# First mixer of a two-layer diffusion backbone: another order of Pool's gate folds and blocks, and of the first scores

**Trace summary.** One profiled execution on the slowest core, in us unless ns is written; L12 is line 12 of the kernel. 1 busy time (PEld: TensorE's weight loads), 2 busy tenths in 40 slices (PEclk: granted clock), 3 DMA queues, 4 the chain that ended last, 5 costly groups with the idle time before them and its releaser, 6 DMA issues.

```text
span 1279.2 us, 14373 instructions
## 1 busy us (share of the span) xinstructions
PE 1169.0 (91%) x4993; PEld 614.9 (48%) x4993; DVE 722.4 (56%) x1551; ACT 384.6 (30%) x838; POOL 238.5 (19%) x316
## 2 busy tenths in 40 slices
PE   6969999999898999899869899999999989899963
PEld 3546564444565445443225555556666434633321
DVE  0589875442643596631147884568886778651115
ACT  1423453224100103211133643535555210411111
POOL 5452220000100010104027010022234110010501
PEclk9989999999999999999989899999999989999997
DMA  9746303373873583799966332234445698199974
GB/s 380 280 151 227 116 1 132 132 213 137 351 269 115 185 325 138 319 418 424 379 254 232 134 123 76 95 128 133 154 130 173 209 403 353 54 407 425 423 285 148
DMA packets 76615, 288.70 MB, mean 226 GB/s; under 512 B 7662, under 2 KB 19150, under 8 KB 62590
## 3 DMA queue, kind: packets, MB, share of 16 engines
q1 hardware_dynamic: 42128, 185.35, 38.0%
q0 software_dynamic: 16992, 64.77, 13.6%
q10 hardware_dynamic: 17424, 37.67, 8.1%
HBM read 259.33 MB, written 28.43 MB: 225 GB/s over the span
## 4 chain that ended last, share of the span: by engine, by line
PE 64%; DVE 12%; DMA 9%; issue 7%; ACT 5%; POOL 1%; SPq 1%; ACTq 0%; POOLq 0%; DVEq 0%
PE bank L640 18%; PE bank L660 11%; PE bank L829 6%; DMA ring<-in_moe_gu 5%; PE bank L1058 4%; PE bank L1239 3%; PE bank L849 3%; DVE arena L2102 2%; DVE arena L2696 2%; PE bank L1094 2%; DVE arena L2127 2%; PE bank L933 2%; PE bank L1026 2%; PE bank L1086 1%; PE bank L1272 1%
## 5 line engine op out<-in xcount | busy, mean ns | idle before, releaser
L640 PE MATMUL bank<-hT,ring 128*128 128x384 f32 x896 | 301.9, 497 | 11.8 <-ACT arena L1692 5.2
L640 PEld LDWEIGHTS bank<-hT,ring 128*128 128x128 f32 x896 | 172.1, 194 | 133.1 <-issue 14.7
L660 PE MATMUL bank<-ring,arena 128*128 128x512 f32 (+1 forms) x512 | 175.6, 610 | 3.2 <-DVE arena L2291 3.2
L2102 DVE SCALAR_TENSOR_TENSOR arena<-arena 128x1024 f32<-128x1024 f32 x106 | 142.7, 1346 | 18.9 <-DMA arena<-in_ada_wT 11.3
L2127 DVE SCALAR_TENSOR_TENSOR arena<-arena,par 128x388 f32<-128x388 f32 x160 | 109.7, 689 | 59.1 <-ACT arena L1692 54.3
L660 PEld LDWEIGHTS bank<-ring,arena 128*128 128x128 f32 (+1 forms) x512 | 72.9, 195 | 96.2 <-issue 88.7
L829 PE MATMUL bank<-arena,hT 128*64 128x512 f32 (+2 forms) x384 | 99.5, 595 | 0.6 <-issue 0.6
L1239 PE MATMUL bank<-hT,ring 128*128 128x384 f32 x256 | 97.2, 505 | 0.8 <-ACT arena L1692 0.8
L1619 POOL TENSOR_TENSOR arena<-arena 128x192 f32<-128x192 f32 x64 | 42.7, 697 | 208.9 <-PE bank L1272 154.1
L1492 POOL DMA_DIRECT2D arena<-in_ada_wT x74 | 39.6, 538 | 201.1 <-DVE arena L2102 193.8
L2768 DVE TENSOR_TENSOR arena<-arena 128x1024 f32<-128x1024 f32 x32 | 41.9, 1310 | 35.3 <-ACT arena L1992 35.3
(11 more groups left out here) (426 smaller groups left out, 1622.8 us busy)
## 6 DMA issues: line engine op xcount, KB each, us to landing
arena<-in_moe_gu SPq DMA_DIRECT2D x50, 1024.0 KB, 18.2
arena<-in_ada_wT POOLq DMA_DIRECT2D x74, 512.0 KB, 6.9
arena<-in_moe_dn SPq DMA_DIRECT2D x28, 1024.0 KB, 16.7
ring<-in_b_w_in SPq DMA_DIRECT2D x40, 512.0 KB, 3.5
ring<-in_a_w_in SPq DMA_DIRECT2D x32, 512.0 KB, 7.4
ring<-in_moe_gu SPq DMA_DIRECT2D x14, 1024.0 KB, 19.7
arena<-acs_rows ACTq DMA_DIRECT2D x32, 384.0 KB, 3.5
yg<-arena ACTq DMA_DIRECT2D x18, 512.0 KB, 8.2
```

Of the source, the lines that this page charges most:

```text
L640: last = mm(keys[j][1][:, 0:T], w[:, k, P * j:P * j + P], hT[:, 4 * half + k, :], start=half == 0 and k == 0, stop=half == 1 and k == 3, s ...
L660: last = mm(keys[t][1][p:p + tokens.shape[1], :], tokens, w[:, j, :], start=k == 0, stop=k == KE - 1, skip_group_check=True)
L2102: ins = ve.scalar_tensor_tensor(out=products, in0=column_slot(i), scalar=1.0, in1=rows[:, v, :], op0=ALU.mult, op1=ALU.mult, accum_out=mod ...
```

**Old kernel.**

- median of three runs: 1284.34 us
- profiled execution, its own time: 1281.19 us
- its span in the profile: 1279.2 us
- granted TensorE clock, mean: 0.966
- TensorE busy (PE): 1169.0 us, 91%
- VectorE busy (DVE): 722.4 us, 56%
- ScalarE busy (ACT): 384.6 us, 30%
- Pool busy (POOL): 238.5 us, 19%
- projection matmuls, line 640: 896, 301.9 us
- convolution taps, line 2127: 160, 109.7 us

**Computes.**

```python
xu, z = jnp.split(h @ w_in, 2, axis=-1)
xc = jax.nn.silu(_dwconv(xu, conv_w, conv_b))           # 5 taps
q = blockdiag(xc, w_q); k = blockdiag(xc, w_k)          # 4x4 blocks
v = blockdiag(xu, w_v)
gates = jnp.concatenate([q, k, v], axis=-1) @ w_gates + b_gates
ig, lf = gates[..., 0], log_sigmoid(gates[..., 1])      # each direction and head
...
s = jnp.einsum('bhsd,bhrd->bhsr', qc, kc) * jnp.exp(logw - m_s[..., None])
num = w_inter * (qc @ C) + s @ vc
```

**Change tried.** In Pool's part the fetches of columns 4 and 5 no longer stand between the folds. The first four pairs of query/key blocks move from ahead of value block 2 to behind value blocks 6, 8, 10 and 12, the fetches of the next columns (`columns(1)`) from behind the last value block to behind block 13. In TensorE's part the first head's decays and scores move ahead of the wait for the gates' rows and of their turn; the banks are renumbered: decays from 2 and 3 to 4 and 5, scores of head 0 from 4 and 5 to 6 and 7, of head 1 from 6 and 7 to 0 and 1, the turn from 1 to 3.

```diff
             def decays(h):
                 for d in range(2):
-                    key, ps = claim(pe, "abc", bank=2 + d if h == 0 else None)
+                    key, ps = claim(pe, "abc", bank=4 + d if h == 0 else None)
...
             def scores(h):
-                early = 4 + 2 * h if h < 2 else None
+                early = (6, 0)[h] if h < 2 else None
...
+            decays(0)
+            scores(0)
             pe.wait_ge(sem("rows_ready"), 1)
-            key, ps = claim(pe, "single", bank=1)
+            key, ps = claim(pe, "single", bank=3)
...
             finish(last, key)
-            decays(0)
-            scores(0)
             scores(1)
-            ring_banks[0], next_bank[0] = 8, 0
+            ring_banks[0], next_bank[0] = 8, 2
...
-            columns(0, 4, 5)
             link(pl.tensor_tensor(out=wide[:, :, 0:32], in0=wide[:, :, 0:32], in1=wide[:, :, 32:64], op=ALU.add))
-            columns(0, 5, 6)
             link(pl.tensor_tensor(out=wide[:, :, 0:16], in0=wide[:, :, 0:16], in1=wide[:, :, 16:32], op=ALU.add))
...
             pl.tensor_copy(gw[:, KE:2 * KE, :], wide[:, 2 * KE:3 * KE, 0:16]).then_inc(sem("gw_ready"), 1)
+            columns(0, 4, 5)
             column_rows(1)
-            for c in range(4):
-                query_key_blocks(c)
             for c in range(2, KE):
                 value_block(c)
-                due = [i for i in range(6, COLUMNS[0]) if sum_after[i - 4] + 1 == max(c, 4)]
-                if due and c >= 4:
+                due = [i for i in range(5, COLUMNS[0]) if max(sum_after[i - 4] + 1, 3) == c]
+                if due:
                     columns(0, due[0], due[-1] + 1)
-            columns(1)
+                if c in (6, 8, 10, 12):
+                    query_key_blocks(c // 2 - 3)
+                if c == 13:
+                    columns(1)
             for c in range(4, KE):
                 query_key_blocks(c)
```

More of the change, by code:

```diff
@@ L1021, in scores @@
                 for i, tiles in enumerate(((0, 1), (2,))):
-                    key, ps = claim(pe, "sc", bank=early + i if early else None, freed_at=(read("qn"), 2 * h + i + 1))
+                    key, ps = claim(pe, "sc", bank=None if early is None else early + i, freed_at=(read("qn"), 2 * h + i + 1))
                     for t in tiles:
```

**Estimate beforehand.** The prediction took VectorE to become the first mixer's limit once TensorE's stop goes. Its terms, 5.9 + 1.5 + 0.9 + about 0.5 = 8.8 us of gain, gave 1275.5 us, range 1269 to 1281 us.

**After the run.** Faster: a run takes 1.2% less time than it did.

The change took the median from 1284.63 us to 1269.94 us (four runs each, 1279.29 to 1288.17 and 1266.37 to 1271.69): a ratio of 0.9882, 95% interval 0.9856 to 0.9908, so 11.8 to 18.5 us less. The profiled execution took 1271.69 us, its span is 1268.8 us at a granted clock of 0.969.

The account below looks back on a forecast made before the run.

Parts of the forecast that it names:

- the second fold's wait: After the third projection: Pool's second gate fold waits for VectorE's column sums, stopping TensorE for 11.0 us; this wait goes.
- Only the part that VectorE lets through counts: First mixer: TensorE gains about 12.5 us, but VectorE idled only 4.2 and 1.7 us before convolutions, so 5.9 us count.
- No gain counted for Pool's wide adds: Gate folds in the first mixer: Pool's wide adds still block VectorE, only earlier, so no gain is counted.
- Earlier columns worth 1.5 us: Before the gates' rows: fetching after value block 13 removes most of VectorE's 2.1 us wait; queries leave about 1.5 us.
- Scores ahead of the turn worth 0.9 us, and up to 1 us from the clock: Scores start perhaps 0.9 us earlier, out of a 1.8 us wait; sparing the clock's drop (0.88) adds up to 1 us.
- VectorE's turned rows: After the turn: VectorE gets the rows about 5 us later, but idles there; TensorE reads its weights much later.
- The way to the other side: Before query/key products: starved TensorE drops its clock, later expert loads absorb the rest; no gain, 1283 us (within 0.5%: 0.30).

**Why the prediction was right, and which terms were not.**

**The main cause.** Pool's two folds of the gate weights waited in its queue behind two column fetches, and these waited 7.88 us and 4.72 us for VectorE's column sums; value blocks 2 and 3 stood behind the folds and eight other blocks, and TensorE stopped 10.96 us for them. (The prediction named the second fold's wait only; the first one's is the longer.) With the folds in one go Pool was done with the gate weights at 57.1 us instead of 70.2 us and TensorE did not stop there. Pool's part of the change alone moved the first product with the cached state from 191.2 us to 184.2 us, of 9.3 us that the whole change gains there, and took the time from 1285.36 us to 1274.32 us. The order of the blocks had next to no part in it: with the four pairs of query/key blocks put back ahead of value block 2, TensorE waited 0.40 us there and the kernel took 0.9878 of the time before, against 0.9882 with the change. The third piece of Pool's part, the earlier fetch of the next columns, gained nothing, as shown below. The folds in one go were not run alone; they are what is left.

**Only the part that VectorE lets through counts: right.** The prediction said that TensorE would gain about 12.5 us behind that stop, and that only 5.9 us of it would last, since VectorE idled for no more than that ahead of its convolutions. TensorE was 12.65 us ahead at the first gate products (70.56 us instead of 83.21 us); VectorE's idle times of 4.16 us and 1.68 us went, and at the last convolution 7.2 us were left. With one tap of four taken off VectorE, 10 us of work, the rows came 6.9 us earlier still: VectorE was the limit.

**No gain counted for Pool's wide adds: 1.4 us too low.** The prediction took it that the folds would block VectorE for as long as before, only earlier. The last convolution ended 7.2 us earlier and not 5.8 us, and the taps of the first mixer were busy 48.77 us instead of 50.15 us, which is that difference. The first sixteen taps, which the folds meet, took 19.05 us instead of 19.61 us; the other 0.8 us lie in later taps.

**Earlier columns worth 1.5 us: wrong, in the trace they cost 0.4 us.** The prediction took the 2.1 us that VectorE waited for the columns' landing and gave 0.6 us back to queries. The wait did go, but from the end of the last convolution to the gates' rows it took 148.07 - 142.28 = 5.8 us instead of 154.90 - 149.50 = 5.4 us. Behind value block 13 the last fetch of the three waits for the last column sum, and value block 14 stands behind it. TensorE idled 2.31 us, was granted 0.74 between 135 and 148 us, and ran the values in 2.93 us instead of 1.60 us and the eight matmuls behind them in 4.42 us instead of 2.75 us; VectorE then waited 1.91 us for the gates. With the fetches behind the last value block, where they had been, this stretch took 3.5 us and VectorE did not wait for the columns either, since the earlier folds already bring the last value block to 134.75 us instead of 146.70 us. That kernel took 1265.85 us against 1269.94 us with the change, but the intervals of the two ratios overlap (0.9841 to 0.9875 and 0.9856 to 0.9908). The cost hangs on about a microsecond: with the query/key blocks put back and the fetches left behind block 13, VectorE's last column sum happened to come 1.4 us earlier, TensorE waited 0.89 us, the clock stayed at 1.00 and the stretch took 3.7 us.

**Scores ahead of the turn worth 0.9 us, and up to 1 us from the clock: the mechanism right, the size low in the trace.** They start only when ScalarE, after its last gate exponential, has emptied their banks; the wait went from 1.82 us to 0.62 us. The scores of both heads took 9.28 us at the full clock instead of 10.63 us. In all 2.5 us, but not reliably: with this part of the change alone the first head's scores ran in 6.31 us and the stretch gained 0.8 us. That kernel's median fell by 5.7 us (1279.66 us against 1285.36 us); the trace, of its slowest execution, doesn't show where. VectorE's turned rows came 6.4 us after it had gone idle, and TensorE did not wait for that, as forecast.

**The way to the other side.** The prediction's rival was that TensorE, starved in small gaps ahead of the query and key products, would fall to its lower clock and lose the gain. The clock did fall there. The stop of 2.31 us and the slow values and products make 5.3 us; about half of it was hidden, because the gates had to wait for the last convolution and its SiLU (ready at 143.12 us) anyhow, and they began at 145.80 us. Later expert loads absorbed nothing: the change was 9.3 us ahead at the product with the state and 10.4 us at the end of the span.

**The total.** The forecast was 1275.5 us, between 1269 and 1281 us; the measured 1269.94 us lies just inside the lower end. The sum was 8.8 us, and the traces show 9.3 us at the end of the changed stretch: 5.8 + 1.4 - 0.4 + 2.5. That they come so near is luck in part: two terms were too low by 1.4 and 1.1 us, one too high by 1.9 us. The medians differ by 14.7 us (11.8 to 18.5). The traced executions differ by 9.5 us only: that of the kernel before (1281.19 us) lies 3.4 us below its median, that of the change (1271.69 us) 1.75 us above, and a second trace of the kernel before took 1282.06 us. So some 5 us of the measured gain stand in no trace. Nor do the two traces show them behind the first mixer: the change is 11.8 us ahead at the output projection (398.70 us instead of 410.49 us), where other waits had changed too, but 10.4 us at the end. A hint is the granted clock of executions without a trace: 0.964 in the median of nine of the kernel before, where its traces have 0.966 and 0.965, and 0.970 to 0.971 in three of the change, where its trace has 0.969. Whether the microseconds come from that, and whether they belong to the change, stays open.

**What to carry to other kernels.**

An in-order queue that holds both computation and transfers with conditions should have the computation that others wait for ahead of every transfer whose condition another engine sets late; here the cost was not on the queue's own engine but on the one that waited at the far end. When a stop of one engine goes, count the idle time of the next engine on the way, not the length of the stop: 11 us of stop were worth 7 us here. After moving a wait, look at what stands behind it in its new place: the same kind of wait came back on a smaller scale two blocks from the end.

**What the runs showed of the hardware.**

A wide Pool instruction can hold up VectorE until it ends. With Pool's multiplication running from 44.02 to 49.45 us in the kernel before, VectorE's first tap took 3.81 us, where a tap takes about 0.65 us otherwise:

```profile
44.02 5.43 POOL L1514 TENSOR_TENSOR arena<-arena 128x3072 f32<-128x3072 f32 x1
...
46.07 3.81 DVE L2127 SCALAR_TENSOR_TENSOR arena<-arena,par 128x388 f32<-128x388 f32 x1 [12.74 <-ACT arena L1692]
```

It ended 0.4 us after Pool's instruction. The Trainium skill, page "SBUF — State Buffer", section "Who interferes with whom", says that a VectorE instruction with two inputs in SBUF contends with a GpSimd instruction that reads SBUF, and that the order of issue decides which of the two is blocked; the trace agrees. How much the folds in one go delay VectorE depends on where they meet its taps: the first sixteen taps took 19.05 us in the change, and 17.59 us in the run with the query/key blocks put back, where Pool's multiplication happened to begin 1.1 us earlier.

TensorE's clock in the scores was not the same for the same order of work: the first head's scores took 4.64 us in the traces of the change and of the two kernels with its blocks or its column fetches put back, 6.31 us with the scores' order alone and 6.33 us with one tap left out, each time after an idle time of 0.62 us and the same query and key products. In the change the clock was granted in full from 165 to 184 us; with the scores' order alone it was 0.50 from 177 to 180 us. A gain that consists of a clock that didn't fall is to be counted as a chance, not as a sum. The Trainium skill, page "TensorE: Matmul & The Clock Gate", section "Part 1: The HAM clock gate", says of a kernel's start that the number of matmuls at the lower clock differs between runs of the same kernel. No run here shows that of one kernel: in the two traces of the kernel before, the scores of both heads took 10.63 and 10.66 us.
